# Sums of squares added up on GpSimd, and a new order of the opening, in a two-layer hybrid trunk

**Trace summary.** The page is one execution under the profiler, slowest core; times in us unless marked ns, Lnnn a source line. Parts: engine busy times, 40 slices in busy tenths (PEclk is TensorE's granted clock), DMA queues, the critical chain, the costliest instruction groups (busy, mean ns, idle before and its releaser), DMA issues.

```text
span 2557.3 us, 34763 instructions; the slowest of 8 cores (2543.7 to 2557.3 us)
## 1 busy us (share of the span) xinstructions
PE 2362.1 (92%) x11465; PEld 1073.4 (42%) x11465; DVE 1325.7 (52%) x2519; ACT 954.3 (37%) x1432; POOL 185.5 (7%) x354
## 2 busy tenths in 40 slices
PE   0899999996777999999999999999998998999997
PEld 0344444442232444444444444444443443444446
DVE  4696233827777743283346316178366684255214
ACT  2545121426325631153134116345176454342111
POOL 0000000010000000100000010000000000000100
PEclk9999999997888999999999999999999999999999
DMA  9755666663221677767677646855658465359532
GB/s 250 163 137 108 137 140 154 138 133 65 49 42 34 124 151 143 136 139 152 134 136 148 115 70 121 164 104 120 126 129 205 89 133 110 61 120 178 100 62 72
DMA packets 141312, 312.56 MB, mean 122 GB/s; under 512 B 53824, under 2 KB 56256, under 8 KB 141136
## 3 DMA queue, kind: packets, MB, share of 16 engines
q0 software_dynamic: 50400, 161.67, 39.9%
q1 hardware_dynamic: 90736, 148.67, 19.3%
HBM read 441.74 MB, written 32.29 MB: 185 GB/s over the span
## 4 chain that ended last, share of the span: by engine, by line
PE 77%; DVE 11%; issue 4%; DMA 3%; ACT 3%; SPq 2%; DVEq 0%; ACTq 0%
PE ps L380 77%; DVE xT_sb L396 3%; SPq L420 2%; DVE HB L396 2%; DVE Ureg L396 1%; DMA Yd_scr<-xT_sb 1%; DMA xT_sb<-xT 1%; DVE Yreg L401 1%; DVE Ureg L401 1%; DVE Yreg L396 1%; ACT xT_sb L391 1%; ACT L391 1%; DVE consts L861 1%; ACT rstd L391 1%; DMA HA<-Td_scr 1%
## 5 line engine op out<-in xcount | busy, mean ns | idle before, releaser
L380 PE MATMUL ps<-HA,ring 128*128 128x512 bf16 x3584 | 816.0, 383 | 21.4 <-ACT Ureg L391 8.7
L380 PE MATMUL ps<-HB,ring 128*128 128x512 bf16 x3072 | 684.8, 381 | 1.1 <-ACT Ureg L391 1.1
L380 PE MATMUL ps<-Ureg,ring 128*128 128x512 bf16 x2720 | 626.3, 383 | 21.4 <-DVE Ureg L396 16.9
L380 PEld LDWEIGHTS ps<-HA,ring 128*128 128x128 bf16 x3584 | 347.7, 98 | 449.2 <-issue 55.0
L396 DVE TENSOR_TENSOR Ureg<-ps,Ureg 128x512 bf16<-128x512 f32 (+1 forms) x384 | 264.6, 689 | 516.2 <-PE ps L380 461.0
L391 ACT ACTIVATE Ureg<-ps 128x512 bf16<-128x512 f32 (+1 forms) x416 | 245.7, 596 | 686.6 <-PE ps L380 641.3
L380 PEld LDWEIGHTS ps<-HB,ring 128*128 128x128 bf16 x3072 | 300.5, 98 | 365.1 <-issue 14.5
L380 PEld LDWEIGHTS ps<-Ureg,ring 128*128 128x128 bf16 x2720 | 265.1, 98 | 346.7 <-issue 39.4
L396 DVE TENSOR_TENSOR sqt<-ps,Yreg 128x512 bf16<-128x512 f32 (+1 forms) x168 | 111.4, 665 | 426.2 <-ACT Yreg L391 406.2
L391 ACT ACTIVATE Yreg<-ps 128x512 f32<-128x512 f32 (+2 forms) x200 | 115.5, 579 | 538.2 <-PE ps L380 533.4
L420 POOL DMA_DIRECT2D ring<-win_r x176 | 93.3, 530 | 1278.0 <-PE ps L380 1227.1
(11 more groups left out here) (95 smaller groups left out, 1102.9 us busy)
## 6 DMA issues: line engine op xcount, KB each, us to landing
ring<-win_r POOLq DMA_DIRECT2D x176, 512.0 KB, 6.3
ring<-ada_r SPq DMA_DIRECT2D x128, 512.0 KB, 4.1
ring<-wout_r POOLq DMA_DIRECT2D x112, 352.0 KB, 5.0
xT_sb<-xT SPq DMA_DIRECT2D x32, 256.0 KB, 9.5
Xs_scr<-xT_sb SPq DMA_DIRECT2D x16, 512.0 KB, 6.6
ring<-glu_r POOLq DMA_DIRECT2D x16, 512.0 KB, 5.1
xT_sb<-Xs_scr SPq DMA_DIRECT2D x16, 512.0 KB, 5.5
outT<-xT_sb SPq DMA_DIRECT2D x24, 256.0 KB, 7.3
```

The lines of the kernel that those rows point to most:

```text
L380: P.op("pe", lambda e: e.matmul(o.ap, l.ap, r.ap, start=start, stop=stop), reads=keys(l, r), writes=keys(o), cost=max(0.8 * l.n, r.n / 2.4 ...
```

**Starting point.**

| what | before |
|---|---|
| time, median of 3 | 2553.61 us (2552.99 to 2553.84) |
| profiled execution: time, span | 2558.83 us, 2557.3 us |
| TensorE busy | 2362.1 us, 92% |
| VectorE busy | 1325.7 us, 52% |
| ScalarE busy | 954.3 us, 37% |
| GpSimd busy | 185.5 us, 7% |
| mean granted TensorE clock | 0.972 of full speed |

**Computes.**

```
def rmsnorm(x, g):
    y = xf * lax.rsqrt(jnp.mean(xf * xf, axis=-1, keepdims=True) + EPS)
    return y * g

def sublayer(x, fn, mod_k, g_pre, g_post, res_weight):
    shift, scale, gate = mod_k[:, 0, None, :], mod_k[:, 1, None, :], mod_k[:, 2, None, :]
    h = rmsnorm(x, g_pre) * (1.0 + scale) + shift
    y = rmsnorm(fn(h), g_post)
    return x + res_weight * gate * y

def swiglu(h, w_in, w_out):
    a, b = jnp.split(h @ w_in, 2, axis=-1)
    return (jax.nn.silu(a) * b) @ w_out
```

**Change tried.** Chosen norms (PRE_CHAIN, POST_CHAIN, the GLU of the second half) no longer send all eight blocks of squares to TensorE. GpSimd adds blocks 0 to 6 in an f32 accumulator, the last of these sums lands in the bf16 slot of block 6, and TensorE takes that sum and block 7: two matmuls in place of eight. These matmuls are planned 4000 ns after their operand, in the last sub-layer's tail 701 ns. At the start of the kernel the norm of the first half is split: its second block of 512 tokens is squared behind the eviction of the second group of FFN matmuls, into eight slots of its own, and its matmuls with the ones come behind the third group. Shift and scale of the first sub-layer get keys of their own for the planner's dependencies, one per column, where before all operations on the same 256 bytes of constants depended on one another. The S5 set-up is recorded behind the first four FFN tiles, and its transposes are planned 2500 ns after their operand. The diff is cut to its core.

```diff
...
                     lat = end - done
                 if ops[s]["eng"] == "pe" and be != "pe" and ops[s]["cls"] < 0:
-                    lat += SLACK
+                    lat += ops[s]["slack"]
                 ready[s] = max(ready[s], done + lat)
...
-        def mm(o, l, r, start=True, stop=True, cls=0):
+        def mm(o, l, r, start=True, stop=True, cls=0, after=(), slack=SLACK):
             P.op("pe", lambda e: e.matmul(o.ap, l.ap, r.ap, start=start, stop=stop), reads=keys(l, r), writes=keys(o),
-                 cost=max(0.8 * l.n, r.n / 2.4 + 2.2) * (4 if r.f32 else 1), cls=cls)
+                 cost=max(0.8 * l.n, r.n / 2.4 + 2.2) * (4 if r.f32 else 1), cls=cls, after=after, slack=slack)
 
         def tr(o, i, ident, cls=-1):
-            P.op("pe", lambda e: e.transpose(o.ap, i.ap, ident.ap), reads=keys(i, ident), writes=keys(o), cost=120.0, cls=cls)
-
-        def act(o, i, func, bias=0.0, scale=1.0, cls=1):
+            P.op("pe", lambda e: e.transpose(o.ap, i.ap, ident.ap), reads=keys(i, ident), writes=keys(o), cost=120.0, cls=cls, slack=2500.0)
+
+        def act(o, i, func, bias=0.0, scale=1.0, cls=1, after=()):
...
+        def plus(o, a, b):
+            P.op("pool", lambda e: e.tensor_tensor(out=o.ap, in0=a.ap, in1=b.ap, op=ALU.add), reads=keys(a, b), writes=keys(o),
+                 cost=250.0 + 2.2 * a.n)
...
-        modc = lambda s, i, n=1: CST.f(o_mod + (s * 24 + i) * 4, [[1, n]])
-        gsc = lambda s, k, n=1: CST.f(o_gs + (s * 8 + k) * 4, [[1, n]])
+        def own(v, nm, i, n):
+            v.key = (nm, i * GRAN, (i + n) * GRAN)
+            return v
+
+        def modc(s, i, n=1):
+            v = CST.f(o_mod + (s * 24 + i) * 4, [[1, n]])
+            return own(v, "mod0", i, n) if s == 0 else v
+
+        def gsc(s, k, n=1):
+            v = CST.f(o_gs + (s * 8 + k) * 4, [[1, n]])
+            return own(v, "gs0", k, n) if s == 0 else v
+
...
-        def sq_slot():
+        PRE_CHAIN = ((1, 0), (2, 1), (3, 0), (3, 1))
+        POST_CHAIN = ((0, 0), (0, 1), (2, 0), (2, 1), (3, 0), (3, 1), (5, 1))
+
+        def stat_to(chain, i, acc, n=512):
+            if chain and i == 0:
+                return acc
             sq_n[0] += 1
-            return SQ.b((sq_n[0] % 2) * 1024, [[1, 512]])
+            return SQ.b((sq_n[0] % 2) * 1024, [[1, n]])
+
+        def stat(chain, i, bank, acc, q, slack=SLACK, after=()):
+            if not chain or i >= 6:
+                if chain and i == 6:
+                    plus(q, acc, q)
+                mm(bank, ones, q, start=(i == (6 if chain else 0)), stop=(i == 7), cls=-1, slack=slack if not chain or slack > SLACK else 4000.0, after=after)
+            elif i > 0:
+                plus(acc, acc, q)
 
         def pre_norm(s, p, yb=None):
             mod_need(s, "a")
             for nn in range(2):
-                for k in range(8):
-                    q = RS.b(6144 + (k % 2) * 1024, [[1, 512]])
-                    act(q, x_at(k, p * HS + nn * 512), AF.Square)
-                    mm(PS(6 + nn), ones, q, start=(k == 0), stop=(k == 7), cls=-1)
+                pre_stats(s, p, nn)
             for nn in range(2):
-                r = RS.f(4096 + nn * 2048, [[1, 512]])
-                act(r, PS(6 + nn), AF.Ln, bias=EPS)
-                act(r, r, AF.Exp, scale=-0.5, cls=-2)
+                pre_rstd(nn)
             for nn in range(2):
-                r = RS.f(4096 + nn * 2048, [[1, 512]])
-                for k in range(8):
-                    tt(y_at(k, nn, yb=yb), x_at(k, p * HS + nn * 512), r, ALU.mult)
-                    act(h_at(p, k, nn * 512), y_at(k, nn, yb=yb), AF.Identity, bias=modc(s, k), scale=gsc(s, k))
+                pre_h(s, p, nn, yb)
+
+        def pre_stats(s, p, nn, slot=None, after=()):
+            chain = (s, p) in PRE_CHAIN
+            acc = RS.f(4096, [[1, 512]])
+            for k in range(8):
+                q = acc if chain and k == 0 else (RS.b(6144 + (k % 2) * 1024, [[1, 512]]) if slot is None else slot(k))
+                act(q, x_at(k, p * HS + nn * 512), AF.Square, after=after)
+                stat(chain, k, PS(6 + nn), acc, q, after=after)
+
+        def pre_rstd(nn):
+            r = RS.f(4096 + nn * 2048, [[1, 512]])
+            act(r, PS(6 + nn), AF.Ln, bias=EPS)
+            act(r, r, AF.Exp, scale=-0.5, cls=-2)
+
+        def pre_h(s, p, nn, yb=None):
+            r = RS.f(4096 + nn * 2048, [[1, 512]])
+            for k in range(8):
+                tt(y_at(k, nn, yb=yb), x_at(k, p * HS + nn * 512), r, ALU.mult)
+                act(h_at(p, k, nn * 512), y_at(k, nn, yb=yb), AF.Identity, bias=modc(s, k), scale=gsc(s, k))
 
...
-        def evac(bank, j, nn):
+        def evac(bank, j, nn, chain=False):
             act(y_at(j, nn), PS(bank), AF.Copy, cls=0)
-            q = sq_slot()
+            acc = RS.f(nn * 2048, [[1, 512]])
+            q = stat_to(chain, j, acc)
             tt(q, PS(bank), y_at(j, nn), ALU.mult, cls=0)
-            mm(PS(4 + nn), ones, q, start=(j == 0), stop=(j == 7), cls=-1)
+            stat(chain, j, PS(4 + nn), acc, q)
+
+        last = [None]
 
         def win(s, p, feed, lo=0, hi=NM):
...
+                    if i == 3:
+                        pre_stats(0, 0, 1, slot=lambda k: U.b(36864 + k * 1024, [[1, 512]]), after=[last[0], mark[1] - 1])
+                        pre_rstd(1)
+                        pre_h(0, 0, 1)
                     for which, bank in ((0, pa), (1, pa + 1)):
                         for k in range(8):
                             mm(PS(bank), rb(slots[m], k * 256 + which * 128), h_at(p, k, nn * 512), start=(k == 0), stop=(k == 7))
...
+                    last[0] = len(P.ops) - 1
...
-                    evac(base + nn, j, nn)
+                    evac(base + nn, j, nn, (s, p) in POST_CHAIN)
...
-                    sq_n[0] += 1
-                    q = SQ.b((sq_n[0] % 2) * 1024, [[1, n]])
+                    acc = RS.f(t * 4, [[1, n]])
+                    q = stat_to((s, p) in POST_CHAIN, j, acc, n)
                     tt(q, PS(bank, 0, [[1, n]]), y, ALU.mult, cls=0)
                     if t == 0 and j < 6:
                         load_last(10 + j, [len(P.ops) - 1])
-                    mm(PS(bk, 0, [[1, n]]), ones, q, start=(j == 0), stop=(j == 7), cls=-1)
+                    stat((s, p) in POST_CHAIN, j, PS(bk, 0, [[1, n]]), acc, q, slack=SLACK + 1.0)
...
-        def glu(yb, each=None):
+        def glu(yb, each=None, chain=False):
...
-                    q = sq_slot()
+                    acc = RS.f(nn * 2048, [[1, 512]])
+                    q = stat_to(chain, j2, acc)
                     act(q, y, AF.Square, cls=0)
                     if each is not None and nn == 1:
                         each(j2, [len(P.ops) - 1])
-                    mm(PS(4 + nn), ones, q, start=(j2 == 0), stop=(j2 == 7), cls=-1)
-
-        pre_norm(0, 0)
+                    stat(chain, j2, PS(4 + nn), acc, q)
+
+        pre_stats(0, 0, 0)
+        pre_rstd(0)
+        pre_h(0, 0, 0)
+        win(0, 0, 0.5, 0, 4)
         s5_setup()
-        win(0, 0, 0.5, 0, 4)
...
-        glu(X)
+        glu(X, chain=True)
```

More of the change, by code:

```diff
@@ L73, in granules, with op @@
         return out
-    def op(self, eng, fn, reads=(), writes=(), chan=None, cost=100.0, cls=1, fset=None, nbytes=0, batch=None, tgt=0.0, after=()):
+    def op(self, eng, fn, reads=(), writes=(), chan=None, cost=100.0, cls=1, fset=None, nbytes=0, batch=None, tgt=0.0, after=(), slack=SLACK):
         i = len(self.ops)
@@ L95, in op @@
         o = dict(i=i, eng=eng, fn=fn, deps=deps, order=set(), chan=chan, cost=cost, cls=cls, fset=fset, nbytes=nbytes,
-                 sig=False, cnt=None, batch=(chan, batch), tgt=tgt)
+                 sig=False, cnt=None, batch=(chan, batch), tgt=tgt, slack=slack)
         if chan is not None:
@@ L391, in act @@
             P.op("act", lambda e: e.activation(out=o.ap, in_=i.ap, func=func, bias=raw(bias), scale=raw(scale)),
-                 reads=r, writes=w, cost=c, cls=cls, fset=TABLE_SET.get(func))
+                 reads=r, writes=w, cost=c, cls=cls, fset=TABLE_SET.get(func), after=after)
         def tt(o, a, b, op, cls=1):
```

**After the run.** The kernel needs nearly the same time, 0.46% less.

The changed kernel takes 2545.69 us against 2553.84 us, each the median of seven executions. Without three slow executions, two of the changed kernel's and one of the other's, the ratio is 0.9954, 95% interval 0.9942 to 0.9966. So the change is faster by 12 us, not by the 42 us that were forecast.

What follows compares the result with a forecast made beforehand. TensorE was taken to set the time once the opening is over. Matmuls 28, opening 10 and transposes 6, less 2 for contention, gave 42 us saved: 2511.5 us expected, between 2496 and 2535.

Steps and rivals of the forecast that it cites:

- every matmul taken out of a full TensorE queue as saved: In 25 sum-of-squares chains, six matmuls fewer each at 0.2155 us per 512 columns: 31 us, counted as 28.
- 2 us for contention: Deduction from the gain for the 150 adds put on GpSimd, in the queue that issues the weight loads.
- two adds fit under 44 matmuls: Per output tile, two GpSimd adds, even at 2.7 us each, fit under its 44 matmuls, 9.5 us.
- The transposes: 6 us expected: In the set-up, the transposes lose 6 of the 9.2 us that TensorE idles ahead of them.
- The opening: 10 us expected: At kernel start, ones matmuls no longer hold the FFN and half of h is written earlier: 10 of 12 to 15 us.
- the 28 us for matmuls: Over all 25 chains, matmuls taken off TensorE give 31 us, counted as 28 because second GLU and tail are less full.
- the way to a slower kernel: GpSimd late, each of 25 chains holding TensorE's or weight loads' queue 2 us: 50 us back, 2561 us; slower 0.07.

**Why the change gave 12 us and not 42.**

The direction was right, the size was not: 42 us were forecast, and the median span of the eight cores fell by 13.7 us. Run in parts, it went from 2548.7 us to 2540.0 with the opening and the transposes alone (8.7 us less), to 2525.0 with the adds behind the output matmuls and in the last GLU as well (15.0 us less), and back to 2535.0 with the adds in the norms before the sub-layers (10.0 us more). These are single executions. Over all executions that enter the ratios the three steps are 8.4 and 15.5 us less and 7.7 us more; the kernels of the last step were not timed side by side.

**The main cause: GpSimd's adds make VectorE late where TensorE depends on it.** The forecast took every matmul taken out of a full TensorE queue as saved, 0.2155 us each, and took off 2 us for contention. That holds behind the output matmuls of FFN 1, where the stage fell from 79.0 to 76.4 us, 12 x 0.2155 = 2.6 us. It fails in the four FFN input stages beside which a post norm runs: they took 155.8 us, twelve matmuls less should have left 153.2 us, and they took 157.2 to 159.0 us. There VectorE works almost without a pause (41 of 47 us beside the post norm before the change, against 21 of 79 us in the output stage behind it; core 1), and its operations with two operands in SBUF last longer when they meet an add: in one of these stages the mean of the post norm's addition x + y rose from 691 to 915 ns, that of its scaling from 744 to 903 ns, while the eviction, with one operand in PSUM, went from 689 to 686. VectorE's evictions wait in the same queue, ScalarE's behind squares that wait for x + y, and TensorE waits for both. With these adds taken out, and 48 matmuls put back, the kernel took 2532.81 us, ratio 0.9901, against 0.9954 with them; with 48 such adds put beside the kernel before, where no other engine waits for them, it took 2575 to 2578 us in place of 2555.

The step of the forecast that failed is the price of the adds: 2 us, because two adds fit under 44 matmuls. Their own time did fit (1.25 to 1.48 us on average); the time that they take from VectorE was left out, and room was looked for only in the output stages, where VectorE has it. In its place the runs show 4.0 to 5.8 us in each of the four input stages, 19 us in all. The 10 us expected from these 48 matmuls (48 x 0.2155) became a loss of 8 to 10 us in the spans: about 20 of the 28 us that are missing there (42 less 13.7).

The Trainium skill, "SBUF — State Buffer", section "SBUF: two separate sides", says that VectorE and GpSimd share a pair of SBUF ports as an exclusive lock, and that a VectorE operation with two SBUF inputs and a GpSimd operation that reads SBUF block one another. The trace agrees: the operation with two SBUF tiles was held (691 to 915 ns), the one with PSUM was not (689 and 686 ns).

**The transposes: 6 us expected, none found.** An idle time in front of one instruction was read as a gain if that instruction came later. But the f32 matmuls of the same set-up loop come next in TensorE's queue and hang on the same VectorE work: with the transposes alone planned later their 9.2 us of waiting went to 0, that of the f32 matmuls from 0.5 to 8.5 us, and the ratio to before was 0.9999 (0.9983 to 1.0014).

**The opening: 10 us expected, about 9 found, but not as told.** TensorE began 24 us earlier (43.0 in place of 67.3 us), and all of it was gone when the first four tiles of both blocks were through, at 97 to 98 us in both kernels: it waited for the modulation vector, for evictions on VectorE, which itself stood 13.7 us before a late modulation tile, and for the second block's h. What remains came later, in the set-up stage: the first output matmul starts 6.9 us earlier with the full change, 8.6 us with the opening and transposes alone. How the new order does that is not shown.

**The adds behind the output matmuls: about 18 of the 28 us for matmuls were theirs, 15 found.** The output stage beside the S5 scan grew from 93.8 to 97.4 us with the change; it is 96.5 us with these adds but without those in the norms before sub-layers, and 93.9 us with no adds at all. In both kernels with these adds TensorE waits there for ScalarE's work for the S5 mixer, 6 us on average over the cores; in the two without them it does not. In the changed kernel (core 1, us in total, times, longest):
```profile
PE ps L380 <- ACT xT_sb L391: 5.4, 2, 4.7
```
Whether the adds slow the scan itself or the sums come too late was not tried.

**What was named as the way to a slower kernel**, GpSimd so late that each of the 25 chained sums holds TensorE's or the weight loads' queue for 2 us, did not come: in the whole span TensorE waited 0.8 us for an add and, after the first load, 0.3 us for weights (slowest core). The danger was not that GpSimd was late, but that it made VectorE late.

**What to carry to other kernels.**

Work that goes from a full engine to an idle one also takes what the two, and their neighbours, share: look at what runs beside it at that moment, and at whether the engine that is held up there has slack, not at its mean load (VectorE was busy 52% of the span and had none where it mattered). An add that nobody waits for, put where the real one would run, prices this in one run. And an idle time in front of an instruction in an ordered queue is a gain only if the next instruction does not wait for the same thing.

**What the runs showed of the hardware.**

GpSimd's add of 128x512, of an f32 sum and a bf16 square, takes 1.15 us on average where none of VectorE's two-tile operations runs beside it (588 adds on the eight cores of the changed kernel), and 1.57 us on average, at most 2.23 us, where one does (516 adds). So the mean of a group goes with what runs beside it. The first group below stands behind output matmuls, the second beside post norms, with the same types of operands (slowest core):
```profile
L413 POOL TENSOR_TENSOR rstd<-rstd,sqt 128x512 f32<-128x512 f32 x75 | 96.5, 1286 | 159.2 <-DVE sqt L396 128.2 <-ACT sqt L391 23.1 <-DVE consts L396 4.1
...
L413 POOL TENSOR_TENSOR rstd<-rstd 128x512 f32<-128x512 f32 x40 | 58.5, 1461 | 66.7 <-ACT rstd L391 58.1 <-PE ps L380 5.9 <-POOL rstd L413 2.0
```
VectorE's two-tile operation of the same size takes 0.69 us. The Trainium skill, "GPSIMD Engine Reference", section 4.1 "Engine selection", gives about twice VectorE's time for operations of two inputs; here 1.15 us against 0.69 us, both undisturbed, is 1.7 times. Not expected was how much of an add passes to VectorE: beside twelve adds of 17.6 us in all, that nobody waited for, its 32 post-norm operations took 6.5 us longer (15.5 and 14.0 us, against 11.1 and 11.9), and the modulation product 1625 ns on average in place of 1216.
